# Blocks 0 and 1 of a mixing sub-layer projected side by side, their values by fourths of the features

## What was changed

w_in's value piece is loaded behind the first piece of w_ada. The columns of w_ada's first four pieces are sorted so that each carries scale and shift of a fourth of the features; after each, that fourth of h of blocks 0 and 1 is made on VectorE, and TensorE adds its part of the values of both blocks. Then h, c, r, k with q and b are projected for block 0 and block 1, each behind the other, all groups of block 0 going into PSUM banks 0 and 1 and all of block 1 into 2 and 3; from block 2 on the groups alternate between the two pairs, as before. Block 1 gets a place of its own for its squares, hin, z, and the two gate exponentials. The attention of block 0 comes after the k and q of block 1, that of block 1 within block 2. The first two blocks and block 2 are written out; the loop runs from block 3. x1 is loaded right behind x0, x3 after the first r projection of block 0; pieces 4 to 11 of w_ada go through three buffers and are multiplied two in block 2, three in block 3, three in block 4. Between ScalarE's parts only the order changes, its steps now being small functions (gzev, vev, ktev, hev, elf, eqf, osqf, erf, orsf).

```diff
-        adab = [r3(fl(R0, 4096, BF16), 8), r3(fl(R0 + 8192, 4096, BF16), 8),
-                r3(fl(X0 + 2 * 8192, 4096, BF16), 8), r3(fl(X0 + 3 * 8192, 4096, BF16), 8)]
+        adab = [r3(fl(o, 4096, BF16), 8) for o in (R0, R0 + 8192, X0 + 2 * 8192, X0 + 3 * 8192, H0)]
+
+        def ada_buf(q):
+            return adab[q] if q < 4 else adab[(0, 1, 4)[(q - 4) % 3]]
+
+        def ada_sem(q):
+            return (q, 16) if q < 4 else ((q - 4) % 3, 16 * (2 + (q - 4) // 3))
+
+
+        def XTo(n):
+            return MIX if n == 1 else XT
+
+        def HINo(n):
+            return H0 if n == 1 else HIN
+
+        def ZAo(n):
+            return H0 + 4096 if n == 1 else ZA
+
+        def EQo(n):
+            return H0 + 8192 if n == 1 else EQ
+
+        def ELo(n):
+            return H0 + 10240 if n == 1 else EL
+
+        def bk(n, side):
+
+            return 2 * n if n < 2 else 2 * side
+
+        def bz(n):
+
+            return 5 if n == 1 else 4
+
+        PIECES = {2: (4, 5), 3: (6, 7, 8), 4: (9, 10, 11)}
...
             def nss(i, bank):
                 e.wait_ge(sem("q_tree"), i + 1)
-                e.matmul(pbs[bank][:, 0:BT[i]], lhsT=ones_f, rhs=fl(XT, BT[i]), start=True, stop=True).then_inc(sem("p_nss"), 1)
+                if i == 2:
+                    e.wait_ge(sem("a_el"), 4)
+                if i == 3:
+                    e.wait_ge(sem("d_mod"), 10)
+                e.matmul(pbs[bank][:, 0:BT[i]], lhsT=ones_f, rhs=fl(XTo(i), BT[i]), start=True, stop=True).then_inc(sem("p_nss"), 1)
 
             def gz(n):
-                e.wait_ge(sem("q_h"), 2 * n + 2)
-                if n == 0:
-                    e.wait_ge(sem("d_mod"), 4)
-                wait_pos(e, "d_out", 4 * (n - 2) + 2)
+                if n < 2:
+                    e.wait_ge(sem("d_h"), 7 + n)
+                    e.wait_ge(sem("d_mod"), 8)
+                else:
+                    e.wait_ge(sem("q_h"), 2 * n - 2)
+                    if n == 2:
+                        e.wait_ge(sem("a_oln"), 2)
+                    else:
+                        e.wait_ge(sem("d_out"), 4 * (n - 2) + 2)
                 w_ready(n, 6)
...
+                    e.wait_ge(sem("a_v"), CH(n) + half + 1)
+                else:
+                    e.wait_ge(sem("d_yc"), 2 * (n - 1) + half + 1)
+                chunk2(n, wh, 2 * half, bk(n, 1) + half).then_inc(sem("p_h"), 1)
...
             def cproj(n, half):
                 if half == 0:
                     w_ready(n, 2)
-                    e.wait_ge(sem("a_v"), CH(n) + 1)
-                else:
-                    e.wait_ge(sem("a_v"), CH(n + 1))
-                chunk2(n, wc_, 2 * half, half).then_inc(sem("p_C"), 1)
+                if n < 2:
+                    e.wait_ge(sem("a_h"), 2 * n + half + 1)
+                else:
+                    e.wait_ge(sem("a_v"), CH(n) + 1 if half == 0 else CH(n + 1))
+                chunk2(n, wc_, 2 * half, bk(n, 0) + half).then_inc(sem("p_C"), 1)
...
             def rproj(n, half):
                 if half == 0:
                     w_ready(n, 3)
-                e.wait_ge(sem("a_h"), 2 * n + half + 1)
-                chunk2(n, wr, 2 * half, 2 + half).then_inc(sem("p_r"), 1)
+                e.wait_ge(sem("d_u" if n < 2 else "a_h"), 2 * n + half + 1)
+                chunk2(n, wr, 2 * half, bk(n, 1) + half).then_inc(sem("p_r"), 1)
...
             def kqproj(n, i):
                 if i == 0:
                     w_ready(n, 4)
-                e.wait_ge(sem("d_u"), 2 * n + i + 1)
-                chunk2(n, wkq, 2 if i == 0 else 0, i).then_inc(sem("p_kq"), 1)
+                e.wait_ge(sem("d_sr" if n < 2 else "d_u"), 2 * n + i + 1)
+                chunk2(n, wkq, 2 if i == 0 else 0, bk(n, 0) + i).then_inc(sem("p_kq"), 1)
 
             def bproj(n, half):
                 if half == 0:
                     w_ready(n, 5)
-                e.wait_ge(sem("d_sr"), 2 * n + half + 1)
-                chunk2(n, wb, 2 * half, 2 + half).then_inc(sem("p_B"), 1)
+                if n >= 2:
+                    e.wait_ge(sem("d_sr"), 2 * n + half + 1)
+                elif half == 0:
+                    e.wait_ge(sem("d_q"), 2 * n + 2)
+                else:
+                    e.wait_ge(sem("d_k"), n + 1)
+                chunk2(n, wb, 2 * half, bk(n, 1) + half).then_inc(sem("p_B"), 1)
...
-            mod(1, 5)
-            nss(0, 0)
-            mod(2, 6)
-            mod(3, 7)
+            nss(0, 6)
+            nss(1, 7)
+
+            for q in range(4):
+                if q:
+                    mod(q, 4 + q)
+                for n in range(2):
+                    e.wait_ge(sem("d_h"), 2 * q + n + 1)
+                    if q == 0:
+                        w_ready(n, 0)
+                    for k in range(2):
+                        for kc in (2 * q, 2 * q + 1):
+                            ins = e.matmul(pbs[2 * n + k][:, :], lhsT=hTb[n][:, kc, k * 128:(k + 1) * 128], rhs=wv[:, kc, :], start=(kc == 0),
+                                           stop=(kc == 7))
+                        if q == 3:
+                            ins.then_inc(sem("p_v"), 1)
             e.wait_ge(sem("s_c3"), 16)
             e.wait_ge(sem("s_c4"), 16)
-            for n in range(NB + 1):
+
+            gz(0)
+            gz(1)
+            gate(0)
+            gate(1)
+            for grp in (hproj, cproj, rproj):
+                for n in range(2):
+                    grp(n, 0)
+                    grp(n, 1)
+            kqproj(0, 0)
+            kqproj(0, 1)
+            nss(2, 4)
+            kqproj(1, 0)
+            kqproj(1, 1)
+            kt_att(0)
+            bproj(0, 0)
+            bproj(0, 1)
+            kv(0)
+            omm(0)
+            ss(0, 1)
+            bproj(1, 0)
+            bproj(1, 1)
+
+            gz(2)
+            vproj(2)
+            hproj(2, 0)
+            hproj(2, 1)
+            gate(2)
+            cproj(2, 0)
+            cproj(2, 1)
+            e.wait_ge(sem("a_el"), 6)
+            mod(4, 4)
+            mod(5, 4, 68)
+            outp(0)
+            kt_att(1)
+            kv(1)
+            rproj(2, 0)
+            rproj(2, 1)
+            omm(1)
+            nss(3, 4)
+            ss(1, 2)
+            kqproj(2, 0)
+            kqproj(2, 1)
+            bproj(2, 0)
+            bproj(2, 1)
+            outp(1)
+            for n in range(3, NB + 1):
...
             nsq(0)
-            nln(0, 0)
-            for n in range(NB + 1):
+            nsq(1)
+            nln(0, 6)
+            nln(1, 7)
+
+            vev(0)
+            vev(1)
+            gzev(0)
+            gzev(1)
+            elf(0)
+            eqf(0)
+            elf(1)
+            eqf(1)
+            hev(0)
+            hev(1)
+            nsq(2)
+            for n in range(2):
+                erf(n, 0)
+                erf(n, 1)
+            nln(2, 4)
+            ktev(0)
+            osqf(0)
+            orsf(0)
+
+            gzev(2)
+            nsq(3)
+            vev(2)
+            hev(2)
+            elf(2)
+            eqf(2)
+            ktev(1)
+            erf(2, 0)
+            erf(2, 1)
+            osqf(1)
+            nln(3, 4)
+            orsf(1)
+            for n in range(3, NB + 1):
...
-            modv(0, 4)
-            modv(1, 5)
-            modscale(0, VN1, 2)
-            nm(0)
-            modv(2, 6)
-            modv(3, 7)
+            for q in range(4):
+                e.wait_ge(sem("p_mod"), q + 1)
+                for v in range(2):
+                    e.tensor_tensor(out=modT[:, v, 2 * q:2 * q + 2, :], in0=r3(pbs[4 + q][:, 34 * v:34 * v + 34], 2),
+                                    in1=V(vec[:, VB + 4 * q + 2 * v:VB + 4 * q + 2 * v + 1], [[1, 2], [0, 17]]), op=ALU.add).then_inc(sem("d_mod"), 1)
+                e.wait_ge(sem("d_mod"), 2 * q + 2)
+                e.scalar_tensor_tensor(out=modT[:, 0, 2 * q:2 * q + 2, :], in0=modT[:, 0, 2 * q:2 * q + 2, :], scalar=1.0,
+                                       in1=V(vec[:, VN1 + 2 * q:VN1 + 2 * q + 1], [[1, 2], [0, 17]]), op0=ALU.add, op1=ALU.mult).then_inc(sem("d_vec"), 1)
+                e.wait_ge(sem("d_vec"), q + 1)
+                for i in range(2):
+                    xt = r3(fl(XTo(i), 2048), 8)
+                    e.wait_ge(sem("a_nrs"), i + 1)
+                    for kc in (2 * q, 2 * q + 1):
+                        ins = e.scalar_tensor_tensor(out=xt[:, kc, :], in0=xsl[i][:, kc, :], scalar=modT[:, 0, kc, 0:1],
+                                                     in1=fl(CUM + 1024 * i, 256), op0=ALU.mult, op1=ALU.mult)
+                    ins.then_inc(sem("d_nm"), 1)
+                    e.wait_ge(sem("d_nm"), 2 * q + i + 1)
+                    e.tensor_tensor(out=hTb[i][:, 2 * q:2 * q + 2, :], in0=xt[:, 2 * q:2 * q + 2, :],
+                                    in1=V(modT[:, 1, 2 * q, 0:1], [[17, 2], [0, 256]]), op=ALU.add).then_inc(sem("d_h"), 1)
             e.wait_ge(sem("s_c2"), 16)
             e.wait_ge(sem("s_c4"), 16)
```

(212 more changed lines are left out.)

140 lines of the change are left out of this document (68 added, 72 removed).

## The program it belongs to

```python
def layer(x, c, gla_state, conv_state, ...):
    mod = (jax.nn.silu(c) @ w_ada + b_ada)[:, None, :]
    sh1, sc1, g1, sh2, sc2, g2 = jnp.split(mod, N_MOD, axis=-1)
    h = rmsnorm(x, norm1_g) * (1 + sc1) + sh1
    m, gla_new, conv_new = mixer(h, ...)
    x = x + g1 * m
    h = rmsnorm(x, norm2_g) * (1 + sc2) + sh2
    f = jnp.square(jax.nn.relu(h @ w_up)) @ w_down
    return x + g2 * f, gla_new, conv_new

def mixer(h, gla_state, conv_state, ...):
    q, k, v, gz, r, bg, cg, hin = jnp.split(h @ w_in, idx, axis=-1)
    logd = jax.nn.log_sigmoid((gz @ w_gate_up + b_gate)) / GATE_NORM
    o, gla_new = gla_recurrence(q, k, v, logd, gla_state)   # 4 heads, dk 64, dv 128
    o = rmsnorm(o, gla_norm_g) * jax.nn.silu(r)
    u = cg * hin
    z = sum(w_conv[j] * u_full[:, j:j + L] for j in range(3))
    return jnp.concatenate([o, bg * z], axis=-1) @ w_out, gla_new, conv_new
```

## The kernel as it stood

| what | before |
|---|---|
| time, median of 3 runs | 901.37 us (896.53 to 919.04) |
| profiled execution, its own time | 895.7 us |
| its span on the slowest core | 894.2 us |
| spans of the eight cores | 888.0 to 894.2 us |
| TensorE busy (matmuls) | 803.7 us, 90% of the span |
| VectorE, ScalarE, GpSimd busy | 395.3, 315.5, 226.8 us |
| HBM read, written | 95.92 MB, 20.12 MB |
| DMA share at the start (first seven of 40 slices) | 0.9 or more, but 0.7 in the seventh |

### One profiled run, no edit

How to read it: one execution, slowest core, us unless ns; L and a number is a source line. 1 busy time by engine, 2 the same in 40 slices (tenths; PEclk the granted TensorE clock), 3 DMA queues, 4 the chain that set the end, 5 groups by cost and what they waited for, 6 DMA issues and landing times.

```text
span 894.2 us, 16923 instructions; the slowest of 8 cores (888.0 to 894.2 us)
## 1 busy us (share of the span) xinstructions
PE 803.7 (90%) x6111; PEld 558.2 (62%) x6120; DVE 395.3 (44%) x827; ACT 315.5 (35%) x624; POOL 226.8 (25%) x254
## 2 busy tenths in 40 slices
PE   0247999999998999799899999999999999999995
PEld 0125788878766777656455656565656565666884
DVE  0105558476567582844321642253135315451622
ACT  1022535335265343632421452244134313421421
POOL 4412443432543634301411021102201110201001
PEclk9998999999999999999999999999999999999998
DMA  9999783464212404796893400040003001200201
GB/s 158 206 206 172 125 184 56 120 141 143 96 51 96 143 2 100 134 196 166 133 171 75 139 5 1 1 142 1 1 9 133 2 1 36 84 1 1 72 1 48
DMA packets 31265, 79.34 MB, mean 89 GB/s; under 512 B 2112, under 2 KB 24400, under 8 KB 25552
## 3 DMA queue, kind: packets, MB, share of 16 engines
q0 software_dynamic: 5328, 37.78, 25.2%
q1 hardware_dynamic: 25856, 40.49, 13.4%
HBM read 95.92 MB, written 20.12 MB: 130 GB/s over the span
## 4 chain that ended last, share of the span: by engine, by line
PE 73%; DMA 11%; DVE 5%; issue 4%; ACT 3%; POOL 2%; another core or an unknown queue 1%; DVEq 0%; POOLq 0%; ACTq 0%; SPq 0%
PE pb L508 24%; PE pb L526 23%; PE pb L269 12%; PE pb L443 5%; DMA mem<-w_down 5%; DMA mem<-w_in 5%; PE pb L308 3%; PE pb L406 1%; PE pb L339 1%; DVE mem L1024 1%; DMA mem<-x1d 1%; PE pb L282 1%; DVE mem L877 1%; PE pb L536 1%
## 5 line engine op out<-in xcount | busy, mean ns | idle before, releaser
L508 PE MATMUL pb<-mem 128*128 128x384 bf16 (+1 forms) x1536 | 242.2, 319 | 4.5 <-DVE mem L1060 4.5
L526 PE MATMUL pb<-mem 128*128 128x384 bf16 (+1 forms) x1536 | 237.4, 317 | 2.0 <-DMA mem<-w_down 1.9
L508 PEld LDWEIGHTS pb<-mem 128*128 128x128 bf16 x1536 | 150.9, 98 | 94.9 <-issue 10.7
L526 PEld LDWEIGHTS pb<-mem 128*128 128x128 bf16 x1536 | 150.1, 98 | 88.3 <-issue 3.0
L269 PE MATMUL pb<-mem 128*128 128x256 bf16 (+1 forms) x1440 | 161.4, 273 | 13.2 <-DMA mem<-w_in 11.4
L1060 DVE SCALAR_TENSOR_TENSOR mem<-pb,mem 128x384 bf16<-128x384 f32 (+1 forms) x192 | 102.2, 535 | 131.2 <-ACT mem L682 131.0
L269 PEld LDWEIGHTS pb<-mem 128*128 128x128 bf16 x1440 | 136.6, 100 | 36.9 <-issue 20.6
L682 ACT ACTIVATE mem<-pb 128x384 f32<-128x384 f32 (+1 forms) x192 | 89.9, 471 | 128.5 <-PE pb L508 80.6
L1072 DVE SCALAR_TENSOR_TENSOR mem<-pb,mem 128x384 f32<-128x384 f32 x40 | 24.7, 618 | 153.9 <-PE pb L526 153.9
L689 ACT ACTIVATE mem<-mem 128x384 f32<-128x384 f32 (+1 forms) x48 | 24.2, 505 | 186.6 <-DVE mem L1072 161.1
L1279 POOL TENSOR_TENSOR mem<-mem 128x384 f32<-128x384 f32 (+1 forms) x36 | 29.9, 831 | 149.0 <-ACT mem L689 149.0
(11 more groups left out here) (119 smaller groups left out, 720.3 us busy)
## 6 DMA issues: line engine op xcount, KB each, us to landing
mem<-w_ada POOLq DMA_DIRECT2D x12, 1024.0 KB, 15.7
mem<-xpT SPq DMA_DIRECT2D x8, 1024.0 KB, 11.2
x1d<-mem SPq DMA_DIRECT2D x16, 512.0 KB, 3.3
mem<-w_up POOLq DMA_DIRECT2D x8, 1024.0 KB, 13.2
mem<-w_down POOLq DMA_DIRECT2D x8, 1024.0 KB, 31.6
mem<-x1d SPq DMA_DIRECT2D x5, 1536.0 KB, 7.0
yT<-mem SPq DMA_DIRECT2D x10, 768.0 KB, 3.5
mem<-w_in POOLq DMA_DIRECT2D x6, 1024.0 KB, 63.5
```

Source lines behind the costliest of these rows:

```text
L508: ins = e.matmul(pbs[f % 4][:, 0:T], lhsT=w[:, kc, :], rhs=h2T[b % 2][:, kc, 0:T], start=(kc == 0), stop=(kc == 7))
L526: ins = e.matmul(pbs[4 + g % 3][:, 0:T], lhsT=w[:, k, :], rhs=aT[:, k, 0:T], start=(k == 0), stop=(k == 31))
```

## A guess before measuring

Weights were taken to bound TensorE up to 90 us, then TensorE itself from the second piece on. Work ending near 128 us instead of 139.3 summed to 11 us; from 901.4 us it forecast 889 us, 880 to 898.

## Measured

About level: a run takes 0.39% more time than it did.

The changed kernel is a little slower than the one before: its ratio to the kernel before is 1.0039, with a 95% interval of 1.0024 to 1.0054, about 3.5 us more on 897.3 us. (All times, ratios and traces compared in this document are of runs in which the cores of both dies had the same clock, of the changed kernel 6 of 20, so its plain median of 924.18 us is not comparable.) The profiled execution took 900.58 us, its cores 891.8 to 899.0 us. TensorE is busy 805.2 us (803.7 before), VectorE 404.5 (395.3), ScalarE 315.1 (315.5), GpSimd 218.9 (226.8).

A forecast was written before the change was run, and what follows sets the result against it.

The forecast's parts named there:

- a sum of 11: Whole kernel: work ending near 128 us instead of 139.3 gains 11 us; without the stall about 20.
- Within 2%: Whole kernel: time within 2% of the kernel before, chance 0.73; faster by over 2% 0.22, slower 0.05.
- The weights bound the kernel at the start, and block 1 fits into the gaps.: Up to 90 us TensorE, busy 35.6, waits for weights; block 1, projected after 90 us before, moves into those gaps.
- Values done near 51 us, h from 55.5 us.: Start, blocks 0 and 1: last landing at 82 to 84 us, values done near 51, h from 55.5 us.
- h, c and r in 22.5 us, then k, q and b of block 0 until 91.: Projections: h, c, r from 55.5 to 78 us, k and q until about 87, block 0's b until 91.
- b of block 1 waits for VectorE, starts near 101 and ends near 105.: Block 1's b waits for its q and k steps on VectorE: about 101 to 105 us, before ending at 118.65.
- The rest of the first half of block 2 and the output of block 0 end near 128 us, 11 us ahead.: After b of block 1: block 2's first half, two w_ada pieces, block 0's output end near 128 us, before 139.3.
- The lead at this point lasts to the end.: After about 128 us: the sum of 11 us is carried to the kernel's end, 889 us from 901.4.
- The base.: Kernel before, as the forecast's start: 901.4 us in total, the same work done at 139.3 us.
- The strongest way to the other side: Serial DVE and GpSimd steps of three blocks stall k and q, later blocks inherit late transfers: 925 us; no own chance.

## Afterwards

### Why the prediction was wrong

It was 889 us (880 to 898), 12.4 us below the 901.4 us that it took for the kernel before, on a sum of 11. The change made the kernel 0.39% slower (1.0024 to 1.0054), about 901 us, outside the range. "Within 2%" was held the likeliest, and came, but with a gain in mind where a small loss was measured.

**The main cause of the measured outcome: a serial start.** The change does take away TensorE's waits for weights (27.2 us from 17 to 140 us), and block 1 is projected in the first 113 us. But the values are made by fourths of the features. Each needs a modulation (TensorE multiplies one piece of w_ada), then VectorE's steps that make a fourth of h, then TensorE's products; and in TensorE's queue each modulation stands behind the products of the fourth before it. So one fourth is a chain through two engines, with next to nothing overlapped: modulation 1.0 us, VectorE's steps up to the first h 2.7 us, then the products of two blocks 3.3 to 3.6 us. That is 7.0 us each, with the first fourth behind the norm of block 1 (x1's squares, tree and sum of squares at 33.3 us). The modulations run at 38.4, 45.4 and 52.4 us, though the last two pieces had landed near 39.1 and 45.5 us. With only the modulations put one fourth ahead in the queue the kernel was at 0.9945 (0.9923 to 0.9966) of the kernel before, 0.94% below the changed one; in the traces its last matmul ended 5.3 us earlier.

The products ran at a granted clock of 0.50 to 0.67 on core 7. That is not what sets the cores apart: on core 1 the record has a granted clock of 1.00 over this stretch, and the products took the same 3.57 us for eight, so why they take 0.43 us each there stays open. The window of core 1 from 40 to 60 us (us, busy us and count of PE, PEld, DVE, ACT and POOL, granted clock, DMA share, GB/s), and one fourth's products on it (L609, eight products):

```profile
40.00:60.00 20.00, 11.88 (x110) 5.56 (x107) 10.64 (x27) 1.06 (x2) 1.59 (x3) 1.00 1.02 197
```

```profile
50.45 3.57 PE L609 MATMUL pb<-mem 128*128 128x512 bf16 x8 [2.71 <-DVE mem L1298]
```

Point by point:

- *The weights bound the kernel at the start, and block 1 fits into the gaps.* Right as to the first half: no wait for w_in is left. What replaced it wasn't foreseen: TensorE's waits from 17 to 140 us sum to 35.8 us, against 39.0 before.
- *Values done near 51 us, h from 55.5 us.* **This is the step that failed.** Measured 59.6 and 64.5 us. The sum timed the values by the landing of the pieces and never added up a fourth's own chain, nor looked at which instruction stands ahead of which in TensorE's queue. With the modulations put one fourth ahead, h started at 57.2 us.
- *h, c and r in 22.5 us, then k, q and b of block 0 until 91.* The sizes held: h, c and r took 22.2 us (64.5 to 86.7), and b of block 0 ended at 101.4 us, 10 us late for having started 9 us late.
- *b of block 1 waits for VectorE, starts near 101 and ends near 105.* Right in its mechanism: 109.8 and 113.4 us, 8 to 9 us late like all else. With the normalizing of block 2 moved ahead of the attention masks of block 0 the wait fell from 3.42 to 0.47 us and the time by 0.32% (1.0007, 0.9989 to 1.0025).
- *The rest of the first half of block 2 and the output of block 0 end near 128 us, 11 us ahead.* 138.1 us on core 7, 1.2 us ahead of the core of the kernel before that the sum was read on (139.3); in the mean of the cores 138.9 against 137.4 us, 1.5 us behind. Beside the late start, two waits of 1.13 and 0.62 us behind the output of block 0 were missing from the sum, 1.3 us more than it had for this part.
- *The lead at this point lasts to the end.* Wrong, a smaller term that the sum put at nothing. From 138.1 us to gz of block 3 (161.2) it takes 23.1 us; the kernel before, from 139.3 to 161.6 us and without 1.6 us for two pieces of w_ada, takes 20.7. One wait of 1.74 us for ScalarE's squares (ACT L907), which come late behind its exponentials, is most of it.
- *The base.* The sum was read on the core that ended last, and at block 3 this core is 1.9 us later than the mean of its cores (161.6 against 159.7). And the time that it started from, 901.4 us, was the median of three runs with one of 919.04 among them; over 20 runs the kernel before takes 897.3 us, so 889 us would have been 8.3 us below it.

Together, at gz of block 3 and in the mean of the cores: 11 us ahead were forecast, 3.9 us behind were measured. Of these 15 us the late start is 9, the waits behind the output of block 0 are 1.3, the stretch behind them is 2.4 and the base 1.9.

Two rows for the point on the lead, from TensorE's timeline of the changed kernel (the wait for ScalarE, and gz of block 3):

```profile
144.83 1.96 PE L455 MATMUL pb<-mem 128*128 128x512 f32 x4 [1.74 <-ACT mem L907]
...
161.19 1.04 PE L337 MATMUL pb<-mem 128*16 128x256 bf16 x8
```

With only the start mended, which is the kernel that the sum describes, the ratio of 0.9945 is 4.9 us, not 11: the late start is the largest error and not the only one. With both orders mended (modulations ahead, and the normalizing of block 2 early, which removes a wait that the sum had counted in) the kernel took 890.3 us, ratio 0.9896 (0.9866 to 0.9926), 9.4 us below the kernel before. The strongest way to the other side that I named, the serial steps of VectorE and GpSimd for blocks 0 to 2, is of the right kind but was looked for behind the values and not in them, and 925 us was far too much.

Two things were not tried. The value piece of w_in and x1 are now loaded ahead of most of w_ada, whose last piece for the start lands near 45.5 us; no run has another order of the loads. And no run mends the wait for ScalarE's squares.

### What to carry to other kernels

Where a load bound stretch gets more work, add up the chain of one step of that work (product, elementwise, product) on its own, and take the later of landing and chain: here the chain had 7.0 us a fourth against some 6 us between landings (near 33.2, 39.1 and 45.5 us), and started late, so it fell further behind. Work cut into steps paid here only with the next step's first product issued ahead of this step's last ones: by fourths in that order the ratio was 0.9945, in one go 0.9990, by fourths in the order of the change 1.0039. When the lead of two kernels is read at a point inside them, compare the mean of the cores and count the work that one of them still owes.

### What the runs showed of the hardware

A wait of 3.42 us on TensorE cost more than its length on some cores: in the kernel with only the modulations moved one fourth ahead, the 32 products behind it (b of block 1) took 6.45 us on core 5 instead of 3.65. In the windows around them (us, busy us and count of PE, PEld, DVE, ACT and POOL, then the granted clock, DMA share, GB/s) the clock fell after a stretch in which TensorE was busy 1.67 of 5 us:

```profile
98.00:103.00 5.00, 1.67 (x4) 0.38 (x2) 4.94 (x12) 2.52 (x4) 1.74 (x2) 0.90 1.00 164
103.00:109.50 6.50, 6.42 (x33) 4.41 (x34) 2.55 (x4) 0.00 (x0) 5.03 (x4) 0.55 0.60 113
109.50:114.00 4.50, 4.50 (x26) 2.28 (x26) 0.69 (x1) 2.65 (x3) 1.02 (x1) 1.00 0.01 4
```

0.55 over 103 to 109.5 us lies near the lower of the two levels (1.2 of 2.4 GHz). On five of eight cores the products were slow, on three they weren't, with the same wait. In the changed kernel it was two of eight (5.32 us), with the values multiplied in one go six, and in the two kernels with the wait at 0.47 us none of sixteen. The Trainium skill ("TensorE: Matmul & The Clock Gate", section "HAM oscillation — how this bites in real kernels") describes such drops behind gaps in a kernel that waits for DMA; the traces agree on these cores, and show it for a wait on VectorE.

VectorE's product of two operands in SBUF (L1294) took up to 1780 ns instead of 479 while GpSimd's tree was running (28.57 to 33.18 us):

```profile
L1294 DVE SCALAR_TENSOR_TENSOR mem<-mem x16: 475/479/1780, 29.4 to 56.3; 128x256 f32<-128x256 f32 x16
```

```profile
28.57 4.61 POOL L1438 TENSOR_TENSOR mem<-mem 128x1024 f32<-128x1024 f32 x3 [4.60 <-ACT mem L753]
...
29.41 3.18 DVE L1294 SCALAR_TENSOR_TENSOR mem<-mem 128x256 f32<-128x256 f32 x2 [11.38 <-ACT mem L761]
...
35.70 0.88 DVE L1294 SCALAR_TENSOR_TENSOR mem<-mem 128x256 f32<-128x256 f32 x2 [1.97 <-ACT mem L761]
```

The Trainium skill ("SBUF — State Buffer", section "Who interferes with whom") says that a VectorE instruction with two SBUF inputs contends with a GpSimd instruction that reads SBUF. The trace agrees: two such products took 3.18 us beside the tree and 0.88 us without it (core 7; 3.19 and 0.88 us on core 1). It cost nothing here, since TensorE was itself waiting for that tree (until 33.32 us).
